# Turning B, K, the values and the normed outputs by TensorE's transpose for the first head of each pair

### What is the reference?

```python
def _rwkv7_step(S, inp):
    r, w, k, v, kk, a = inp
    sa = jnp.einsum('dbhij,dbhj->dbhi', S, -kk)
    S = S * w[..., None, :] + sa[..., None] * (kk * a)[..., None, :] + v[..., None] * k[..., None, :]
    y = jnp.einsum('dbhij,dbhj->dbhi', S, r)
    return S, y
...
    _, ys = lax.scan(_rwkv7_step, S0, seq)
    y = jnp.moveaxis(ys[:, 0] + jnp.flip(ys[:, 1], axis=0), 0, 1)
    mean = jnp.mean(y, axis=-1, keepdims=True)
    var = jnp.mean(jnp.square(y - mean), axis=-1, keepdims=True)
    y = ((y - mean) * lax.rsqrt(var + GN_EPS)).reshape(B, L, D_RWKV) * ln_w + ln_b
```

### Which lines change?

`turned` replaces `both` in the three places where the second operand is the identity and a chunk is to be transposed. The first head of a pair goes through `nc.tensor.transpose`, the second still through the product with the identity. The identity products that carry the state (in `pe_step`) stay as they are.

```diff
@@ -2910,6 +2910,12 @@
                                            skip_group_check=not (start and stop))
         return last
 
+    def turned(self, out, src):
+
+        nc, ident, (one, two) = self.c.nc, self.c.ident, self.halves()
+        nc.tensor.transpose(out(one), src(one), ident[one, one])
+        return nc.tensor.matmul(out(two), src(two), ident[two, two], start=True, stop=True)
+
     def pe_step(self, pe, p, n, part):
...
@@ -3055,8 +3061,7 @@
         pe.wait_ge(*self.at("XT", 10 * k + 2 * (LEVELS - 1) + (banks is self.F_BANK)))
         for d in range(2):
             for n in range(NCH):
-                last = self.both(lambda r: self.bank(banks[d])[r, n, :], lambda r: src[r, d, n, :],
-                                 lambda r: self.c.ident[r, r])
+                last = self.turned(lambda r: self.bank(banks[d])[r, n, :], lambda r: src[r, d, n, :])
         last.then_inc(*self.done(name))
...
@@ -3086,8 +3091,7 @@
             for n in range(NCH):
-                last = self.both(lambda r: out[r, n, :], lambda r: u[r, 2 * HP + p, n * C7:(n + 1) * C7],
-                                 lambda r: self.c.ident[r, r])
+                last = self.turned(lambda r: out[r, n, :], lambda r: u[r, 2 * HP + p, n * C7:(n + 1) * C7])
             last.then_inc(*self.done("vt"))
...
@@ -3100,7 +3104,7 @@
             for n in range(NCH):
-                last = self.both(lambda r: out[r, n, :], lambda r: self.yp[r, n, :], lambda r: self.c.ident[r, r])
+                last = self.turned(lambda r: out[r, n, :], lambda r: self.yp[r, n, :])
             last.then_inc(*self.done("turn"))
```

### Where does the old version spend its time?

The page is one execution under the profiler, slowest core; times in us unless marked ns, Lnnn a source line. Parts: engine busy times, 40 slices in busy tenths (PEclk is TensorE's granted clock), DMA queues, the critical chain, the costliest instruction groups (busy, mean ns, idle before and its releaser), DMA issues.

```text
span 2921.0 us, 43018 instructions
## 1 busy us (share of the span) xinstructions
PE 2863.0 (98%) x19334; PEld 2365.6 (81%) x19334; DVE 1467.3 (50%) x1431; ACT 1085.4 (37%) x1176; POOL 174.8 (6%) x94
## 2 busy tenths in 40 slices
PE   9999999999999999999999999999998998999998
PEld 7787788888889888888888888788877886888886
DVE  6766553443454544343454344555666555544432
ACT  5554532222454732222342223442244432332222
POOL 1002110000100010000110000330000000100001
PEclk9999999999999999999999999999999999999999
DMA  4220022323222022223222233321240003222222
GB/s 148 73 76 2 30 87 101 101 90 119 101 90 87 30 87 88 100 101 108 101 98 90 101 103 112 112 80 65 87 133 4 3 5 133 87 101 101 98 98 79
DMA packets 44887, 249.06 MB, mean 85 GB/s; under 512 B 8443, under 2 KB 12283, under 8 KB 17184
## 3 DMA queue, kind: packets, MB, share of 16 engines
q1 hardware_dynamic: 43552, 242.11, 24.2%
q10 hardware_dynamic: 1152, 4.19, 0.4%
HBM read 237.90 MB, written 8.39 MB: 84 GB/s over the span
## 4 chain that ended last, share of the span: by engine, by line
PE 91%; DVE 5%; ACT 3%; issue 1%; DMA 0%; POOL 0%; SPq 0%; DVEq 0%; ACTq 0%
PE ps L667 75%; PE ps L2909 6%; PE ps L1522 1%; PE ps L2493 1%; PE ps L2203 1%; PE ps L3961 1%; PE ps L2477 1%; PE ps L3944 1%; PE ps L3973 1%; PE ps L2174 0%; PE ps L3083 0%; DVE wlo L274 0%; DVE gdn_conv L1147 0%; ACT whi L268 0%; PE ps L426 0%
## 5 line engine op out<-in xcount | busy, mean ns | idle before, releaser
L274 DVE TENSOR_TENSOR wlo<-wraw,whi 128x2048 fp32r<-128x2048 f32 x210 | 486.5, 2317 | 911.0 <-ACT whi L268 906.9
L268 ACT ACTIVATE whi<-wraw 128x2048 fp32r<-128x2048 f32 x210 | 402.1, 1915 | 900.1 <-PE ps L667 900.1
L667 PE MATMUL ps<-ffn_xh,whi 128*128 128x512 f32 x1408 | 549.2, 390 | 0.2 <-DVE wlo L274 0.2
L667 PE MATMUL ps<-ffn_xh,wlo 128*128 128x512 f32 x1408 | 547.8, 389 | 0.0
L667 PE MATMUL ps<-ffn_xl,whi 128*128 128x512 f32 x1408 | 547.8, 389 | 0.0
L667 PEld LDWEIGHTS ps<-ffn_xh,whi 128*128 128x128 f32 x1408 | 264.3, 188 | 57.0 <-DVE wlo L274 1.0
L667 PEld LDWEIGHTS ps<-ffn_xl,whi 128*128 128x128 f32 x1408 | 264.3, 188 | 55.6 <-issue 0.7
L667 PEld LDWEIGHTS ps<-ffn_xh,wlo 128*128 128x128 f32 x1408 | 264.3, 188 | 54.7
L667 PE MATMUL ps<-ffn_uh,whi 128*128 128x512 f32 x704 | 274.1, 389 | 0.0
L667 PE MATMUL ps<-ffn_uh,wlo 128*128 128x512 f32 x704 | 273.9, 389 | 0.0
L667 PE MATMUL ps<-ffn_ul,whi 128*128 128x512 f32 x704 | 273.9, 389 | 0.0
(11 more groups left out here) (518 smaller groups left out, 4485.9 us busy)
## 6 DMA issues: line engine op xcount, KB each, us to landing
wraw<-in_weights SPq DMA_DIRECT2D x211, 1024.0 KB, 4.9
gates_kept<-gates_tmp ACTq DMA_DIRECT2D x8, 512.0 KB, 4.1
mix_gate<-gates_kept SPq DMA_DIRECT2D x8, 512.0 KB, 11.2
h<-in_x SPq DMA_DIRECT2D x4, 512.0 KB, 8.3
mix_y<-hz_kept SPq DMA_DIRECT2D x2, 1024.0 KB, 6.4
out<-out SPq DMA_DIRECT2D x4, 512.0 KB, 3.1
wraw<-in_weights SPq DMA_DIRECT2D x2, 512.0 KB, 6.7
ple_raw<-in_p SPq DMA_DIRECT2D x4, 256.0 KB, 5.2
```

The lines of the kernel that those rows point to most:

```text
L268: c.nc.scalar.activation(c.whi[:, j % 2, :], c.wraw[:, j % 2, :], ACT.Copy).then_inc(c.hi_ready, 1)
L274: c.nc.vector.tensor_tensor(c.wlo[:, j % 2, :], c.wraw[:, j % 2, :], c.whi[:, j % 2, :].bitcast(F32), ALU.subtract).then_inc(c.lo_ready, 1)
L667: last = nc.tensor.matmul(pair[:, m, :], a, b, start=opens and n == 0 and wa + xa == 0, stop=closes and n == len(ks) - 1 and wa == 1)
```

### How long did it take before?

| | |
|---|---|
| profiled execution, its own time | 2922.75 us |
| span of the profile | 2921.0 us |
| PE busy | 2863.0 us (98%), 19334 matmul instructions |
| PE weight loads busy | 2365.6 us (81%) |
| VectorE busy | 1467.3 us (50%) |
| ScalarE busy | 1085.4 us (37%) |
| share of the chain that ended last: PE / L2909 (`both`) | 91% / 6% |
| granted TensorE clock, mean | 0.997 |

### What was expected?

TensorE was taken to bound the kernel where the change acts. Savings of 6 to 11 ns per pair of heads, 1 to 2 us in all, were taken as 1.5 us, giving 2917.7 us, between 2913 and 2930.

### Faster or slower?

Change in run time: +3.8%.

The kernel with the change takes 3030.97 us (median of 4 runs, 3027.9 to 3033.65) against 2919.27 us before, a ratio of 1.0379 with a 95% interval of 1.0361 to 1.0397: 111.7 us slower. The profiled execution has a span of 3026.1 us and a mean granted clock of 0.974, against 2921.0 us and 0.997.

What follows compares the result with a forecast made beforehand.

Steps and rivals of the forecast that it cites:

- What a turn gains or loses lands nearly whole in the end time: Around the end of a pair's build, the turns of B and K stand in one 6.77 us piece of the chain of waits.
- A transpose costs what one instruction of a product costs, half of a product: On the full array, a transpose was read as 122 ns against 112 ns for one of a float32 product's two instructions.
- Two heads stream at the same time in their quarters: In a turn of B, 64-column instructions came every 29.5 ns, against some 56 ns expected from the full array.
- The second head's two instructions alone set the pace, 107 to 112 ns, with the transpose beside them: In each turn, a pair of heads takes 107 to 112 ns against 118, saving 6 to 11 ns, 1 to 2 us in all.
- The way to the other side: In turns, transpose and other quarter's product run one after the other, 56 and 112 ns: 2928.8 us; slower overall given 0.28.

### Why was the prediction wrong?

The forecast was 2917.7 us, 1.5 us faster; 3030.97 us was measured, 111.7 us slower.

The main cause is the alternation. A turn transposes the chunks of a pair of heads, and with the change each chunk is one alternation: a transpose for the first head (one instruction) and a product with the identity for the second (two instructions), each in its own 64x64 quarter of the array. In these quarters TensorE waits at every change of kind. At the full clock the product started 0.17 us after the transpose, its second instruction 0.10 us later, and the next transpose 0.16 us after that: 0.43 us, where the two products of before took 0.118 us. With the same transposes and products only regrouped, within each turn all of the first head ahead of all of the second, the kernel took 2935.62 us, 95 us less than with the change. With the waits came a second loss: TensorE's clock stood at its low level (1.2 GHz in place of 2.4) for longer.

Step by step:

- *What a turn gains or loses lands nearly whole in the end time.* This held. TensorE was busy 107.6 us longer in an execution whose span was 105.1 us longer. And with products alone, grouped by head, a turn of 16 chunks took 1.46 us more; eight of these and eight turns of half the size give an estimated 17.5 us, and the kernel took 18.3 us more.
- *A transpose costs what one instruction of a product costs, half of a product.* This held for transposes among themselves: in the regrouped kernel they followed each other every 0.058 us, against some 0.056 us that the forecast estimated for one instruction in a quarter. (On the full array it read 122 ns for a transpose; that average holds a first gap of 0.17 us, and the other starts lie 0.11 us apart.)
- *Two heads stream at the same time in their quarters.* This held. With plain products only, grouped by head in place of alternating, a turn of B took 3.35 us against 1.89 us and the kernel 2937.71 us against 2919.41 us.
- *The second head's two instructions alone set the pace, 107 to 112 ns, with the transpose beside them.* This is the step that failed. The pace was 430 ns at the full clock and 650 ns at the low one. The forecast carried over from plain products that neighbours in different quarters overlap, and never asked whether a transpose may be in flight together with a product. The row of the full array that it used for the price of a transpose had four transposes in a row and could not show it.
- *The way to the other side: 50 ns more for each pair of heads, 9.6 us in all.* This rival had the right sign, and neither the mechanism nor the size. It took the transpose and the product to share the array badly across the two quarters and added only their streaming times. The wait comes at each change of kind, 0.31 us more per alternation in sum, and the other quarter is not needed for it: with transposes and products alternating in the first quarter alone an alternation also took 0.43 us, and that kernel, with half as many of them, took 2993.07 us.
- *The clock.* No term of the sum held it. 192 x 0.31 = 60 us is what the waits cost at the full clock; the other 52 us are, by subtraction, the price of the clock at its low level. The granted clock was 0.50 during the first pair's turns of B and K (1.00 before), where an alternation took 0.65 us, and its mean fell to 0.974, from 0.997 in the profiled execution of the kernel before (up to 0.999 in others). A mean clock of 0.974 is an estimated 2 x (1 - 0.974) x 3026.1 = 157 us at the low level, which can cost at most half of that, 79 us, where work takes twice as long there; the 52 us lie within it. With 96 alternations (all in the first quarter) the same estimate gives 108 us at the low level, and with 64 (only the values and outputs turned so) 59 us; that last kernel lost 39.8 us, of which 20 us are waits. Regrouped, with the same 192 transposes, the mean clock was 0.995 to 0.999 in the four runs, so it was the alternation, not the transposes themselves, with which it fell.

What the wait is tied to is narrower than "a change between transpose and product". Where transposes and products alternated on the full 128x128 array, in an earlier stage, they followed each other every 0.11 us per instruction with no wait between the kinds. The Trainium skill, "TensorEngine Tiling (Array Packing)", section "Key Properties", says that changing the tiling mode drains TensorE, and its "Gotcha 2: Feature Incompatibilities" that column tiling excludes the transpose mode for float32. By these, each transpose here would leave the mode of four quarters and each product return to it. The trace agrees as far as it can: the profile labels both kinds as 64*64, so the mode itself is not in its rows, but the 0.15 us from the start of a quarter product to that of a full-size transpose behind it is nearly the 0.16 us from a quarter product to a quarter transpose. That the quarter transpose runs in another mode is therefore argued; that the wait exists in quarters and not on the full array is shown.

### What carries over to other kernels?

Count changes, not instructions: where the array is used in quarters, an alternation of a float32 transpose and a product took 0.31 us more than the two products that it replaced, so leave the identity products, or put all transposes of a stage in one block. Such a block still gives up the overlap of the two heads (a regrouped turn took 3.02 us against 1.89 us), so in this kernel no order that was run beats the plain products that alternate between the heads. A kernel with both heads turned by transposes was not run. Where waits of TensorE grow, look at the granted clock of the same stretch before any sum of durations is trusted: the waits were about half of the loss, and the clock, by subtraction, the other half.

### What did the runs show of the hardware?

- The order of independent products matters when they sit in different quarters: alternating, an instruction of 64 columns took 29.5 ns; grouped by quarter 59 ns from start to start within a group, and 52 ns on average over the turn (3.35 us for 64), as the groups overlap a little where they meet.
- The busy share hides such waits. PE read 20.70 us busy of 20.70 us in the stretch where it did 104 instructions; the count per microsecond and the starts show them. Against the Trainium skill, "Perfetto Trace Analysis", section "Transposes", which advises transposes over standard matmuls for logical transposes, the measurement decides here: 3030.97 us with half of these turns' chunks made so, among products, and 2919.27 us with none.
- The granted clock fell from 1.00 to 0.50 behind or inside turns that alternate: at 2178.6 us, 0.8 us behind the end of such a turn and though dense products followed at once, and at 2233.2 us inside the next. Behind the same turn at 2174 us of the kernel with only values and outputs changed it stayed at 1.00. What decides between the two was not tested.
- A fall needs no transpose. The kernel before had one too in its profiled execution, at about 2276.3 us, behind two waits of TensorE for VectorE (0.56 and 0.97 us), and it lasted some 10 us:

```profile
2274.20 1.15 PE L2909 MATMUL ps<-rw_X,rw_LT 64*64 64x64 f32 x32 [0.56 <-DVE rw_X L3369]
2276.32 0.69 PE L2909 MATMUL ps<-rw_Zs,rw_XT 64*64 64x64 f32 x8 [0.97 <-DVE rw_Zs L3307]
```

```profile
2268.00:2276.00 8.00, 6.79 (x188) 5.71 (x184) 6.99 (x14) 3.06 (x8) 0.00 (x0) 1.00 0.02 4
2277.00:2286.00 9.00, 9.00 (x138) 7.43 (x136) 3.05 (x6) 2.35 (x6) 0.00 (x0) 0.50 0.01 2
```
